# Sixteen of the 32 decode top-k rounds moved behind the state-space groups, and the attention gates put ahead of the attention branch

## The chip, the cores and the metric

One NeuronCore of a Trainium2 chip runs the whole kernel. The metric is the device time of one execution in microseconds (us): before the change 1763.58 us, the median of 3 runs (1763.26 to 1765.01). The engines are called PE (TensorE), DVE (VectorE), ACT (ScalarE), POOL (GpSimd) and SP (SyncE, whose queue issues almost all loads and stores).

## The reference, cut to what matters

One decoder layer is computed for 512 new positions of a prompt and for 8 sampled tokens ("decode"), everything in float32. The 520 rows go through the layer side by side, so each dense tile covers both parts.

```python
q, k, v, iq, ik, iw, z, xbc, dt, ga, gm = split(rmsnorm(x) @ w_in)
# decode: per sampled token, scores over 2048 cached keys and the new one
idx = top_k(scores, 256)                 # 8 rows of 2049 scores, 256 picked from each
k_sel, v_sel = cache_k[page, row], cache_v[page, row]
attn_o = softmax(q @ k_sel) @ v_sel
ssm_o  = gated state-space branch, 8 groups of heads
mix = sigmoid(ga) * (attn_o @ w_attn_br) + sigmoid(gm) * (ssm_o @ w_ssm_br)
x = x + mix @ w_out ;  x = x + ffn(rmsnorm(x)) ;  y = rmsnorm(x)
```

## The kernel before, in words

**Dense tiles.** Every matrix product is cut into tiles of 128 output columns by 520 rows (two halves of 260). `dense(pe, n, pair, lhs, rhs)` makes tile number n; it first waits until ACT has read tile n - 2 (`dense_read`), since two tiles share four banks of the accumulator memory, and it counts `dense_done` when it is done. The trace records two matmul instructions for each call, so a tile over 8 blocks of weights has 32 records and one over 16 blocks has 64. All these matmuls carry line L351. Weights come through a ring of six 1 MB slots; the SP queue fills them in an order written out by hand, and each `load` waits for the tile that frees its slot. The tables `F_...` say how many loads a slot has had before a use.

**Order by hand.** Each engine has its own program, written out as straight code, with semaphores between them. Nothing is planned at run time; an engine that waits holds everything behind it in its own program.

**The state-space groups.** Eight groups run in a loop (`group`, PE L932, ACT L1268, DVE L1622). PE threads the input-projection tiles of the next group between the small matmuls of this one. DVE does the convolution taps (L1635), the SiLU (L1642), the decode state (L1672 to L1686), then per chunk c = 0 to 3 the update of the state hT (copy at L1697 for c = 0, decay at L1699 and addition at L1702 after it), and last the group's output Y (L1709 to L1717). PE's `step_y(g, c)` (L923 to L929) needs the hT of the chunk before (`h_done`), and the masked decay matrices M and Cx of its own chunk, which ACT makes from `step_a` and POOL multiplies (L1907, L1910). `spread_norm` (L387) needs the reciprocals of DVE (L401), which come after the SiLU and a root on ACT (L395).

**The decode top-k.** A round takes the eight largest of 2049 scores on eight partitions: `max` (L1596), `max_index` (L1601), `match_replace` that cuts them out (L1603), and a copy of the indices into `sel_idx` (L1605). 256 indices need 32 rounds. `top(g, *pieces)` puts twelve pieces, four rounds, into each of the eight groups: piece 0 after the reciprocals (so behind `recip_norm`), pieces 1 and 2 after xw, 3 to 8 after the mask CBm, 9 and 10 after the hT copy of c = 0, 11 after the update of c = 1.

**The last group and the tail.** In group 7 six gate tiles of the state-space branch (`last_tile`) take the place of the next group's projection; their tanh goes to `gates_ahead`. After the group, PE's order is: `sbr(0, 0)`, `sbr(0, 1)`; two transposes of `sel_idx` (L995, "positions"), which wait for all 32 rounds; `sbr(1, 0)`, `sbr(1, 1)`, `sbr(2, 0)`; the key stage (below); `sbr(2, 1)`; two transposes of the logits (L1031); the fourth pair of gate tiles of the branch (N_SBR + 12, + 13); `sbr(3, 0)`, `sbr(3, 1)`; transposes of the probabilities (L1041, L1042); two attention-gate tiles; the value stage (64 records of four columns, L1056); then attention-branch and attention-gate tiles in turn by pairs; then the output projection (L1062 and below), the second norm and the FFN. An `sbr` tile has 16 blocks, a gate or attention tile 8.

**Positions, keys, values.** When ACT has read the transposed positions (L1358), DVE turns them into row numbers `gidx` in six small operations (L1751 to L1758). POOL then gathers 16 times 128 rows of keys, and after `mixed` has reached 4 (four sbr tiles gated) 16 times 128 rows of values, by indirect DMA (L1929), both into `KV` in the work area. In the key stage PE transposes the keys of a token (L1012, four), ACT copies them (L1366), and PE makes the logits (L1024), token by token with two buffers; the first copy stands in ACT's program behind the read of `sbr(2, 0)` (L1351).

**Gating.** ACT reads a finished sbr tile into `mix` (L1351, halved), and DVE multiplies by one plus the tanh of its gate (`gated`, L1734), counting `mixed`. An attention tile is read to `stage` (L1387), gated (L1790) and added to `mix` (L1794).

Of the kernel before, what the change touches and what calls it, by code (L numbers as in the profile page):

```python
# [26 lines left out]
P = 128  # L27
D = 1024
SEQ = 512
NB = 8  # L30
# [46 lines left out]
def build(nc, x_prompt, x_sample, cache_k, cache_v, cache_idx_k, state_ssm, state_conv, page_table,  # L77
# [5 lines left out]
    with ExitStack() as ctx:  # L83
# [189 lines left out]
        KV, da = W(da, 2, 16, 256)  # L273
# [36 lines left out]
        N_ATT, N_OUT, N_FFN, N_DOWN, N_END = 86, 102, 110, 154, 162  # L310
# [3 lines left out]
        F_SBR = [10, 2, 8, 2, 2, 2]  # L314
        F_ATT = [13, 5, 9, 4, 4, 3]
        F_OUT = [15, 6, 10, 5, 5, 5]
        F_FFN = [15, 7, 11, 6, 6, 5]
        F_DOWN = [21, 12, 16, 6, 6, 11]
# [122 lines left out]
        def _(sp):  # L441
# [156 lines left out]
            freed = ((N_SBR + 14, None), (None, None), (N_SBR + 16, None), (N_ATT + 2, N_ATT + 4))  # L598
            for it in range(4):
                load(sp, ATT_SLOTS[it][0], w_block(w_in, C_GA + it * 256), freed[it][0])  # L600
                load(sp, ATT_SLOTS[it][1], w_block(w_attn_br, it * 256), freed[it][1])
            for u in range(4):
                load(sp, OUT_SLOTS[u], w_block(w_out, 256 * u), N_ATT + 6 + 2 * u)
            for it in range(2):
                n = N_ATT + 14 if it == 0 else N_OUT + 2
                load(sp, FFN_SLOTS[it][0], w_block(w_ffn_gate, it * 256), n)
                load(sp, FFN_SLOTS[it][1], w_block(w_ffn_up, it * 256), n + 2)
# [28 lines left out]
        def _(pe):  # L636
# [197 lines left out]
            def last_tile(i, k0=0, k1=KT):  # L834

                s, j = GM_SLOTS[i // 2], i % 2
                if j == 0 and k0 == 0:
                    pe.wait_ge(w_in_slot[s], 16 * (F_SBR[s] + 1))
                dense(pe, N_SBR + i, j, block_of(s, j), xns, k0=k0, k1=k1)
# [142 lines left out]
            def sbr(it, j):  # L982
                slots = SBR_SLOTS[it]
                for s in slots:
                    pe.wait_ge(w_in_slot[s], 16 * (F_SBR[s] + (2, 1, 3, 2)[it]))
# [11 lines left out]
            sbr(1, 0)  # L997
            sbr(1, 1)
            sbr(2, 0)
# [7 lines left out]
            def turn_keys(b):  # L1007
                if b >= 2:
                    pe.wait_ge(S("KT_ready"), b - 1)
                for o in range(2):  # L1010
                    for kv in range(2):
                        mm = pe.transpose(ps[:, 4 + b % 2, (2 * o + kv) * P:(2 * o + kv + 1) * P],  # L1012
                                          KV[:, 0, NB * o + b, kv * P:(kv + 1) * P], ident)
# [14 lines left out]
            sbr(2, 1)  # L1028
# [4 lines left out]
            pe.wait_ge(w_in_slot[GM_SLOTS[3]], 16 * (F_SBR[GM_SLOTS[3]] + 1))  # L1033
            for j in range(2):
                dense(pe, N_SBR + 12 + j, j, block_of(GM_SLOTS[3], j), xns)
            sbr(3, 0)
            sbr(3, 1)

# [5 lines left out]

            for it in range(4):
                ga_slot, at_slot = ATT_SLOTS[it]
                pe.wait_ge(w_in_slot[ga_slot], 16 * (F_ATT[ga_slot] + it // 3 + 1))
                for j in range(2):
                    dense(pe, N_ATT + 4 * it + j, j, block_of(ga_slot, j), xns)
                if it == 0:  # L1050
                    pe.wait_ge(S("decode_read"), PTD_READY)
                    pe.wait_ge(S("values_in"), 16 * 16)
                    for b in range(NB):
                        for kv in range(2):
                            for o in range(2):
                                mm = pe.matmul(ps[:, 5, 8 * b + 4 * kv:8 * b + 4 * kv + 4],  # L1056
                                               KV[:, 1, NB * o + b, kv * P:(kv + 1) * P],
                                               pTd[:, o, b, 4 * kv:4 * kv + 4], start=(o == 0), stop=(o == 1))
                    mm.then_inc(S("tensor_mark"), 1)
                    pe.wait_ge(S("vector_mark"), DO_READY)  # L1060
                pe.wait_ge(w_in_slot[at_slot], 16 * (F_ATT[at_slot] + it // 3 + 1))
                for j in range(2):  # L1062
                    dense(pe, N_ATT + 4 * it + 2 + j, j, block_of(at_slot, j), [uT[:, k, :] for k in range(KT)])

            for u in range(4):
                pe.wait_ge(w_in_slot[OUT_SLOTS[u]], 16 * (F_OUT[OUT_SLOTS[u]] + 1))
# [51 lines left out]
        def _(act):  # L1118
# [221 lines left out]
            def gate_tile(n, j, free):  # L1340
# [4 lines left out]
                act.activation(two(gate[:, j, :]), tile_out(j), ACT.Tanh, scale=0.5).then_inc(S("dense_read"), 1)  # L1345
# [8 lines left out]
            act.wait_ge(S("dtop_kept"), 4 * NG + OPEN)  # L1354
            sbr(0, 0)
            sbr(0, 1)
            act.wait_ge(S("tensor_mark"), POS_TURNED)
            act.activation(pos, ps[:, 4, 0:16], ACT.Copy).then_inc(S("decode_read"), 1)  # L1358
            sbr(1, 0)
            sbr(1, 1)  # L1360
            sbr(2, 0)
# [5 lines left out]
            sbr(2, 1)  # L1367
# [5 lines left out]
            for j in range(2):  # L1373
                gate_tile(N_SBR + 12 + j, j, 5 + j)
            sbr(3, 0)
            sbr(3, 1)
# [3 lines left out]
            for it in range(4):  # L1380
                for j in range(2):
                    gate_tile(N_ATT + 4 * it + j, j, 8 + 2 * it + j - 1)
                for j in range(2):
                    act.wait_ge(S("dense_done"), N_ATT + 4 * it + 3 + j)
                    if it:
                        act.wait_ge(S("mixed"), 8 + 2 * it + j - 1)
                    act.activation(two(stage[:, j, :]), tile_out(j), ACT.Copy, scale=0.5).then_inc(S("dense_read"), 1)  # L1387
# [47 lines left out]
        def _(v):  # L1435
# [151 lines left out]
            def top(g, *pieces):  # L1587


                best, row = dm8[0:NB, :], smp[0:NB, :]  # L1590
                for piece in pieces:
                    r = piece // 3
                    if piece % 3 == 0:
                        v.wait_ge(S("dtop_cut"), 4 * g + r + OPEN)
                        v.sem_inc(S("pad"), 1)
                        v.max(best, row).then_inc(S("dtop_max"), 1)  # L1596
                    elif piece % 3 == 1:
                        v.wait_ge(S("dtop_max"), 4 * g + r + 1)
                        v.wait_ge(S("dtop_kept"), 4 * g + r + OPEN)
# [22 lines left out]
            def group(g, prev, more):  # L1622
# [68 lines left out]
                for c in range(4):  # L1691
# [11 lines left out]
                    if c == 0:  # L1703
                        top(g, 9, 10)
# [286 lines left out]
```

## Time and profile before

| | |
|---|---|
| median of 3 runs, no profile | 1763.58 us |
| span of the profiled execution | 1790.0 us |
| PE busy in that span | 1685.6 us (94%) |
| DVE busy | 764.1 us (43%) |
| ACT busy | 400.6 us (22%) |
| POOL busy | 217.7 us (12%) |
| mean granted clock of TensorE over the span | 0.956 |

The span is that of the one profiled execution, from its first to its last instruction; no separate device time of that execution is given. It is 26.4 us longer than the median of the runs without a profile. A busy time sums an engine's instructions; a wait stands in brackets ahead of the instruction that it holds, with what released it. The granted clock is 1.00 at 2.4 GHz and 0.50 at 1.2 GHz; a value between is a mean over a stretch.

### The profile page before, as it was taken

To read this page: it belongs to the slowest core of one execution; us is meant where nothing else is said; L and a number is where in the kernel's file an instruction comes from. 1 tells how busy PE (TensorE), PEld (TensorE's weight loads), DVE (VectorE), ACT (ScalarE), POOL (GpSimd) and SP (SyncE) were. 2 spreads that over 40 slices of the span, in tenths; PEclk is the share of its full clock that TensorE was granted. 3 is DMA by queue.
4 is the path that set the end of the run, shared out by engine and by line. 5 is a ranking of instruction groups with operands and counts; after the bars stand their busy time and mean duration, and the time that the engine had idled before them with its cause. 6 is when DMAs were issued, how large, how long until landed. Compare 5 with 4: busy or idle time off the path is not lost. (4 is left out here: it accounts for less than half of the span.)

```text
span 1790.0 us, 21883 instructions
## 1 busy us (share of the span) xinstructions
PE 1685.6 (94%) x8411; PEld 1430.7 (80%) x8411; DVE 764.1 (43%) x1192; ACT 400.6 (22%) x855; POOL 217.7 (12%) x224
## 2 busy tenths in 40 slices
PE   6998998999999999999889799999999999999997
PEld 5886876887777778878768688888788888888886
DVE  3314886179989999898871000001120101000002
ACT  3013236224334342243320010000211111110002
POOL 1000110024122231241221500000000000000000
PEclk8998989999999999999999879899999999999997
DMA  6111122223313313221224404122212222221201
GB/s 196 47 36 48 47 66 79 72 68 83 95 54 97 97 54 96 56 72 47 78 71 139 123 1 141 48 71 83 82 48 71 83 81 70 70 65 56 92 0 48
DMA packets 153482, 131.12 MB, mean 73 GB/s; under 512 B 11410, under 2 KB 149938, under 8 KB 153410
## 3 DMA queue, kind: packets, MB, share of 16 engines
q1 hardware_dynamic: 150610, 121.93, 22.6%
q0 software_dynamic: 2816, 8.39, 1.6%
q8 instruction: 42, 0.69, 0.2%
q14 instruction: 14, 0.11, 0.0%
HBM read 117.26 MB, written 13.27 MB: 73 GB/s over the span
## 5 line engine op out<-in xcount | busy, mean ns | idle before, releaser
L351 PE MATMUL ps<-xn,ring 128*128 128x260 f32 x4160 | 945.4, 387 | 7.6 <-DVE xn L434 3.3
L351 PEld LDWEIGHTS ps<-xn,ring 128*128 128x128 f32 x4160 | 789.4, 191 | 134.2 <-issue 3.8
L351 PE MATMUL ps<-work,ring 128*128 128x260 f32 x960 | 210.7, 382 | 0.0
L351 PEld LDWEIGHTS ps<-work,ring 128*128 128x128 f32 x960 | 182.4, 190 | 28.0
L351 PE MATMUL ps<-ssm_o,ring 128*128 128x260 f32 x512 | 120.9, 399 | 2.8 <-issue 2.8
L351 PEld LDWEIGHTS ps<-ssm_o,ring 128*128 128x128 f32 x512 | 102.2, 200 | 20.4 <-issue 3.4
L1800 DVE TENSOR_TENSOR xT<-xT,work 128x520 f32<-128x520 f32 x16 | 11.2, 700 | 192.3 <-ACT work L1398 192.3
L1907 POOL TENSOR_TENSOR ring<-ring 128x512 f32<-128x512 f32 x32 | 40.5, 1265 | 331.8 <-ACT ring L1261 331.8
L1814 DVE SCALAR_TENSOR_TENSOR work<-work 128x520 f32 (+1 forms) x22 | 15.4, 700 | 145.9 <-ACT work L1413 145.9
L1596 DVE MAX8 work<-work 8x8 f32<-8x2049 f32 x32 | 72.8, 2273 | 0.6
L1601 DVE FIND_INDEX8 dix<-work 8x8 uint32<-8x2049 f32 x32 | 72.8, 2274 | 0.0
L1603 DVE MATCH_REPLACE8 work<-work 8x2049 f32<-8x2049 f32 x32 | 72.5, 2266 | 0.0
L1818 DVE TENSOR_TENSOR work<-work 128x520 f32 (+1 forms) x22 | 15.4, 700 | 130.8 <-ACT work L1417 130.8
L1635 DVE SCALAR_TENSOR_TENSOR work<-work 128x512 f32<-128x512 f32 x96 | 67.0, 769 | 7.3 <-ACT work L1271 7.3
L1734 DVE SCALAR_TENSOR_TENSOR work<-work 128x520 f32<-128x520 f32 x8 | 5.6, 700 | 136.7 <-ACT work L1351 114.5
L351 PE MATMUL ps<-uT,ring 128*128 128x260 f32 x256 | 59.6, 395 | 0.4 <-DVE uT L1784 0.4
L351 PEld LDWEIGHTS ps<-uT,ring 128*128 128x128 f32 x256 | 50.4, 198 | 8.7 <-DVE uT L1784 0.5
L1257 ACT ACTIVATE ring<-ps,work 128x128 f32<-128x128 f32 x128 | 36.5, 367 | 79.3 <-PE ps L910 79.3
L1398 ACT ACTIVATE work<-ps 128x520 f32<-128x520 f32 x16 | 9.7, 603 | 194.4 <-PE ps L351 194.4
L1231 ACT ACTIVATE work<-ps 128x520 f32<-128x520 f32 x32 | 18.2, 593 | 129.1 <-PE ps L351 129.1
L1790 DVE SCALAR_TENSOR_TENSOR work<-work 128x520 f32<-128x520 f32 x8 | 5.6, 700 | 91.8 <-ACT work L1387 91.8
L1417 ACT ACTIVATE work<-ps 128x520 f32<-128x520 f32 x22 | 13.3, 604 | 134.8 <-PE ps L351 134.8
(299 smaller groups left out, 1711.6 us busy)
## 6 DMA issues: line engine op xcount, KB each, us to landing
ring<-in_w_in SPq DMA_DIRECT2D x34, 1024.0 KB, 5.3
ring<-in_w_ffn_gate SPq DMA_DIRECT2D x11, 1024.0 KB, 5.3
ring<-in_w_ffn_up SPq DMA_DIRECT2D x11, 1024.0 KB, 5.3
ring<-in_w_in SPq DMA_DIRECT2D x16, 512.0 KB, 5.3
work<-in_state_ssm SPq DMA_DIRECT2D x16, 512.0 KB, 6.3
out<-work SPq DMA_DIRECT2D x16, 512.0 KB, 4.0
ring<-in_w_ssm_br SPq DMA_DIRECT2D x8, 1024.0 KB, 6.5
ring<-in_w_ffn_down SPq DMA_DIRECT2D x8, 1024.0 KB, 5.1
```

What stands on the lines that cost most here:

```text
L351: mm = pe.matmul(ps[0:m, 2 * pair + h, 0:TH], lhs[k], rhs[k][:, h * TH:(h + 1) * TH], start=(k == 0), stop=(k == len(lhs) - 1))
L1231: act.activation(two(raw[:, i, 3:T + 3]), tile_out(i % 2), ACT.Copy).then_inc(S("dense_read"), 1)
L1257: act.activation(M2[:, c % 2, r * P:(r + 1) * P], abc[:, r * P:(r + 1) * P], ACT.Relu, scale=-1.0, bias=atg[:, c, r:r + 1]).then_inc(S("E_ ...
L1417: act.activation(two(stage[:, j, :]), tile_out(j), ACT.Copy).then_inc(S("dense_read"), 1)
L1596: v.max(best, row).then_inc(S("dtop_max"), 1)
L1601: v.max_index(dix[:], best, row).then_inc(S("dtop_index"), 1)
L1603: v.match_replace(row, best, row, -3.3e38).then_inc(S("dtop_cut"), 1)
L1635: v.scalar_tensor_tensor(xc[:, i, 0:SEQ], raw[:, i, t:t + SEQ], cw[:, 5 * i + t:5 * i + t + 1], xc[:, i, 0:SEQ], ALU.mult, ALU.add).then_i ...
L1800: v.tensor_tensor(xT[:, n, :], xT[:, n, :], stage[:, n % 2, :], ALU.add).then_inc(S("res_added"), 1)
L1814: v.scalar_tensor_tensor(hs[j], gate[:, j, :], 1.0, hs[j], ALU.add, ALU.mult).then_inc(S("silu_h"), 1)
L1818: v.tensor_tensor(hs[j], hs[j], stage[:, j, :], ALU.mult).then_inc(S("hid_ready"), 1)
L1907: g.tensor_tensor(m, m, CBm[:, c:c + 1, :].broadcast_to((P, 4, P)), ALU.mult).then_inc(S("M_ready"), 1)
```

## The change

The top-k is split: each group keeps two rounds (one around the reciprocals and xw, one behind CBm), and the other 16 stand on DVE after the last group, two at a time, with the gating of one sbr tile behind each pair but the last. On PE all four sbr pairs and the last pair of gate tiles run first, then the positions are transposed; the attention gates are computed ahead into their own buffer `gates_att`, five tiles ahead of the key stage, one behind it, one behind the logits' transposes and one behind the probabilities'; the value stage follows; then the eight attention-branch tiles without a gate between. The values are gathered into the area of `ssm_o`, which is free only after the last sbr tile (N_SBR + 16), so POOL waits for that and not for `mixed`. The ring slots and SP's order of loads follow the new order. The same products and sums are computed.

Buffers and ring slots:

```diff
-        KV, da = W(da, 2, 16, 256)
+        keys, da = W(da, 16, 256)
+        da += 4096
+        gates_att, o3 = O(0, KT, T)
+        vals, o3 = O(o3, 16, 256)
...
-        SBR_SLOTS = [(0, 1), (3, 4), (0, 1), (3, 4)]
-        GM_SLOTS = [0, 1, 2, 5]
-        ATT_SLOTS = [(5, 0), (1, 2), (3, 4), (5, 0)]
+        SBR_SLOTS = [(0, 1), (3, 4), (2, 5), (1, 3)]
+        GM_SLOTS = [0, 1, 2, 0]
+        GA_SLOTS = [4, 2, 5, 0]
+        ATT_SLOTS = [1, 3, 4, 5]
```

SP's loads behind the second sbr pair's (`load_ga`, `load_att` and `load_out` load one slot each, after the tile named):

```diff
-            load(sp, GM_SLOTS[3], w_block(w_in, C_GM + 768))
-            load_sbr(2, (N_SBR + 8, None))
-            load_sbr(3, (N_SBR + 10, None))
...
+            load_sbr(2, (N_SBR + 6, None))
+            load(sp, GM_SLOTS[3], w_block(w_in, C_GM + 768), N_SBR + 8)
+            load_sbr(3, (None, N_SBR + 10))
...
+            load_ga(0, None)
+            load_ga(1, N_SBR + 12)
+            load_ga(2, None)
+            load_ga(3, N_SBR + 14)
+            load_att(0, N_SBR + 16)
+            load_att(1, None)
+            load_att(2, N_GA + 2)
+            load_out(1, N_GA + 4)
+            load_att(3, N_GA + 6)
+            load(sp, FFN_SLOTS[0][1], w_block(w_ffn_up, 0), N_GA + 8)
+            load_out(0, N_ATT + 2)
+            load_out(2, N_ATT + 4)
+            load_out(3, N_ATT + 6)
```

PE, after the last group (the transposes, the key stage and the value stage between these lines stay as they were, apart from `keys` and `vals` for `KV`):

```diff
+            def ga(it, j):
+                s = GA_SLOTS[it]
+                if j == 0:
+                    pe.wait_ge(w_in_slot[s], 16 * (F_GA[it] + 1))
+                dense(pe, N_GA + 2 * it + j, j, block_of(s, j), xns)
...
-            sbr(0, 0)
-            sbr(0, 1)
-
-            pe.wait_ge(S("dtop_kept"), 4 * NG + OPEN)
+            for it in range(3):
+                sbr(it, 0)
+                sbr(it, 1)
+            pe.wait_ge(w_in_slot[GM_SLOTS[3]], 16 * (F_GM[3] + 1))
+            for j in range(2):
+                dense(pe, N_SBR + 12 + j, j, block_of(GM_SLOTS[3], j), xns)
+            sbr(3, 0)
+            sbr(3, 1)
+
+            pe.wait_ge(S("dtop_kept"), ROUNDS + OPEN)
...
-            sbr(1, 0)
-            sbr(1, 1)
-            sbr(2, 0)
+            for it in range(2):
+                ga(it, 0)
+                ga(it, 1)
+            ga(2, 0)
...
-            sbr(2, 1)
+            ga(2, 1)
...
+            ga(3, 0)
...
+            ga(3, 1)
...
             for it in range(4):
...
+                att(it, 0)
+                att(it, 1)
```

ACT reads in the order of PE's tiles; its wait for the gating is kept for the second pair only:

```diff
             def sbr(it, j):
                 act.wait_ge(S("dense_done"), SBR_TILES[it] + 1 + j)
-                if it:
-                    act.wait_ge(S("mixed"), 2 * it)
+                if it == 1:
+                    act.wait_ge(S("mixed"), 2)
...
+            def ga(it, j):
+                gate_tile(N_GA + 2 * it + j, j, gates_att[:, 2 * it + j, :])
```

DVE, in the group and after the last one (`top_max`, `top_index` and `top_cut` are the three parts of a round with the same instructions and waits as before):

```diff
-                top(g, 1, 2)
+                top_index(GROUP_ROUNDS * g)
+                top_cut(GROUP_ROUNDS * g)
...
-                top(g, 3, 4, 5, 6, 7, 8)
+                top_max(GROUP_ROUNDS * g + 1)
+                top_index(GROUP_ROUNDS * g + 1)
+                top_cut(GROUP_ROUNDS * g + 1)
...
-                    if c == 0:
-                        top(g, 9, 10)
-                    if c == 1:
-                        top(g, 11)
...
+            done = GROUP_ROUNDS * NG
+            for n in range(done, ROUNDS):
+                top_max(n)
+                top_index(n)
+                top_cut(n)
+                if n % 2 and n < ROUNDS - 1:
+                    gated((n - done) // 4, (n - done) // 2 % 2)
+
...
-            gated(1)
-            gated(2, 0)
+            gated(3, 1)
```

POOL:

```diff
                 if kind:
-                    g.wait_ge(S("mixed"), 4)
+                    g.wait_ge(S("dense_done"), N_SBR + 16)
...
-                        g.indirect_dma_start(KV[:, kind, c, :], None, rows,
+                        g.indirect_dma_start((vals if kind else keys)[:, c, :], None, rows,
```

## Rows read from the trace of the kernel before

**Rows 1.** The page: its first line, the span of the profiled execution.

```profile
span 1790.0 us, 21883 instructions
```

**Rows 2.** PE's waits, whole span: total us, times, longest.

```profile
PE ps L387 <- DVE rt L401: 23.3, 11, 3.1
PE ps L923 <- DVE work L1702: 11.9, 9, 1.8
PE ps L1024 <- ACT work L1366: 9.8, 1, 9.8
...
PE ps L351 <- issue: 2.8, 4, 1.1
```

**Rows 3.** One pass of the group loop: length, busy us of each engine, granted clock, DMA.

```profile
504.68:575.90 71.22, 66.75 (x387) 56.27 (x386) 64.57 (x76) 24.99 (x58) 19.43 (x18) 0.98 0.28 78
```

**Rows 4.** DVE in order of time, the pass before: start, us, instruction, [idle before].

```profile
489.02 0.40 DVE L1697 COPY work<-ps 128x256 f32<-128x256 f32 x1
...
494.51 0.42 DVE L1702 TENSOR_TENSOR work<-work,ps 128x256 f32<-128x256 f32 x1
...
498.49 0.42 DVE L1702 TENSOR_TENSOR work<-work,ps 128x256 f32<-128x256 f32 x1
...
500.85 0.42 DVE L1699 TENSOR_TENSOR work<-work 128x256 f32<-128x256 f32 x1 [0.70 <-PE ps L929]
```

**Rows 5.** PE in order of time, the same pass.

```profile
489.62 0.45 PE L923 MATMUL ps<-ring,xdt 128*64 128x128 f32 x4
...
496.11 0.45 PE L923 MATMUL ps<-ring,xdt 128*64 128x128 f32 x4
...
497.19 0.70 PE L929 MATMUL ps<-ring 128*128 128x256 f32 x2
499.06 0.45 PE L923 MATMUL ps<-ring,xdt 128*64 128x128 f32 x4 [1.18 <-DVE work L1702]
```

**Rows 6.** DVE in order of time: two rounds' starts in group 7.

```profile
903.56 2.27 DVE L1596 MAX8 work<-work 8x8 f32<-8x2049 f32 x1
...
910.76 2.28 DVE L1596 MAX8 work<-work 8x8 f32<-8x2049 f32 x1
```

**Rows 7.** POOL, DVE and PE in order of time, end of group 7.

```profile
925.65 1.25 POOL L1910 TENSOR_TENSOR ring<-ring,work 128x512 f32<-128x512 f32 x1
927.29 0.42 DVE L1702 TENSOR_TENSOR work<-work,ps 128x256 f32<-128x256 f32 x1
927.86 0.70 PE L923 MATMUL ps<-ring,xdt 128*64 128x128 f32 x4 [1.83 <-DVE work L1702]
```

**Rows 8.** The chain that ended last: start us, us, what.

```profile
941.95 29.90 PE ps L351 x128
...
1066.72 42.08 PE ps L351 x192
```

**Rows 9.** DVE, POOL, ACT and PE in order of time, positions to key stage.

```profile
973.14 0.17 DVE L1751 TENSOR_SCALAR work<-work 128x16 f32<-128x16 f32 x1
975.24 1.01 POOL L1929 DMA_INDIRECT work<-in_cache_k,gidx  x1 [38.47 <-DVE gidx L1758]
...
989.46 0.60 ACT L1351 ACTIVATE work<-ps 128x520 f32<-128x520 f32 x1 [16.90 <-remote]
990.09 0.70 DVE L1734 SCALAR_TENSOR_TENSOR work<-work 128x520 f32<-128x520 f32 x1 [15.13 <-ACT work L1351]
...
1020.71 1.09 PE L1012 MATMUL ps<-cst,work 128*128 128x128 f32 x8
1029.49 0.60 ACT L1351 ACTIVATE work<-ps 128x520 f32<-128x520 f32 x1 [22.30 <-issue]
```

**Rows 10.** Groups of POOL: the gathers of keys and of values.

```profile
L1929 POOL DMA_INDIRECT work<-in_cache_k,gidx x16 | 15.6, 972 | 43.0 <-DVE gidx L1758 38.5 <-issue 4.6
L1929 POOL DMA_INDIRECT work<-in_cache_v,gidx x16 | 15.1, 945 | 17.4 <-DVE work L1734 12.8 <-issue 4.6
```

**Rows 11.** DMA queue of 1000 to 1035 us: packets, MB, share of 16 engines.

```profile
q8 instruction: 1, 0.02, 0.2%
```

More of the change, by code:

```diff
@@ L1344, in gate_tile @@
                     act.wait_ge(S("mixed"), free)
-                act.activation(two(gate[:, j, :]), tile_out(j), ACT.Tanh, scale=0.5).then_inc(S("dense_read"), 1)
+                act.activation(two(dst), tile_out(j), ACT.Tanh, scale=0.5).then_inc(S("dense_read"), 1)
             def sbr(it, j):
                 act.wait_ge(S("dense_done"), SBR_TILES[it] + 1 + j)
-                if it:
-                    act.wait_ge(S("mixed"), 2 * it)
+                if it == 1:
+                    act.wait_ge(S("mixed"), 2)
                 act.activation(two(mix[:, 2 * it + j, :]), tile_out(j), ACT.Copy, scale=0.5).then_inc(S("dense_read"), 1)
+            def ga(it, j):
+                gate_tile(N_GA + 2 * it + j, j, gates_att[:, 2 * it + j, :])
             act.wait_ge(S("ssm_ready"), 2 * NG)
-            act.wait_ge(S("dtop_kept"), 4 * NG + OPEN)
-            sbr(0, 0)
-            sbr(0, 1)
+            for it in range(3):
+                sbr(it, 0)
+                sbr(it, 1)
+            for j in range(2):
+                gate_tile(N_SBR + 12 + j, j, gate[:, j, :], 5 + j)
+            sbr(3, 0)
+            sbr(3, 1)
             act.wait_ge(S("tensor_mark"), POS_TURNED)
             act.activation(pos, ps[:, 4, 0:16], ACT.Copy).then_inc(S("decode_read"), 1)
-            sbr(1, 0)
-            sbr(1, 1)
-            sbr(2, 0)
+            for it in range(2):
+                ga(it, 0)
+                ga(it, 1)
+            ga(2, 0)
             for b in range(NB):
@@ L1372, in _ @@
                            accum_out=dsum).then_inc(S("decode_read"), 1)
[L1373 to L1376, printed above, removed]
+            ga(3, 0)
             act.wait_ge(S("tensor_mark"), DP_TURNED)
             act.activation(pTd.rearrange("p o b h -> p (o b h)"), ps[:, 4, 0:128], ACT.Copy).then_inc(S("decode_read"), 1)
[L1380 to L1387, printed above, removed]
+            ga(3, 1)
+            for n in range(KT):
+                act.wait_ge(S("dense_done"), N_ATT + n + 1)
+                if n >= 2:
+                    act.wait_ge(S("mixed"), KT + n - 1)
+                act.activation(two(stage[:, n % 2, :]), tile_out(n % 2), ACT.Copy, scale=0.5).then_inc(S("dense_read"), 1)
             def residual(n0, before, i):
@@ L1585, in _, with top_max, top_index, top_cut @@
             v.wait_ge(S("cwg_ready"), 12)
[L1587 to L1599, printed above, removed]
-                        v.sem_inc(S("pad"), 1)
-                        v.max_index(dix[:], best, row).then_inc(S("dtop_index"), 1)
-                    else:
-                        v.match_replace(row, best, row, -3.3e38).then_inc(S("dtop_cut"), 1)
-                        v.wait_ge(S("dtop_index"), 4 * g + r + 1)
-                        v.tensor_copy(sel_idx[0:NB, bass.ds(32 * g + 8 * r, 8)], dix[:]).then_inc(S("dtop_kept"), 1)
+            def top_max(n):
+                v.wait_ge(S("dtop_cut"), n + OPEN)
+                v.sem_inc(S("pad"), 1)
+                v.max(dm8[0:NB, :], smp[0:NB, :]).then_inc(S("dtop_max"), 1)
+            def top_index(n):
+                v.wait_ge(S("dtop_max"), n + 1)
+                v.wait_ge(S("dtop_kept"), n + OPEN)
+                v.sem_inc(S("pad"), 1)
+                v.max_index(dix[:], dm8[0:NB, :], smp[0:NB, :]).then_inc(S("dtop_index"), 1)
+            def top_cut(n):
+                v.match_replace(smp[0:NB, :], dm8[0:NB, :], smp[0:NB, :], -3.3e38).then_inc(S("dtop_cut"), 1)
+                v.wait_ge(S("dtop_index"), n + 1)
+                v.tensor_copy(sel_idx[0:NB, bass.ds(8 * n, 8)], dix[:]).then_inc(S("dtop_kept"), 1)
             def z_gate(g):
```

131 lines of the change are left out of this document (61 added, 70 removed).

## The prediction, made before the change was run

> **What bounds the kernel now.** I read the views in this order: the span of the page, PE's waits, one pass of the group loop engine by engine, then the orders of time of the loop, of the end of group 7 and of the tail. The profiled execution spans 1790.0 us [rows 1], 26.4 us more than the median of the runs without a profile, 1763.58. I make the sum as a difference on the profiled span and add it to the median; that the 26.4 us may lie just where the difference is made is one of the doubts below.
>
> PE bounds the kernel. A pass of the group loop takes 71.22 us and PE is busy for 66.75 of them, at a granted clock of 0.98. DVE is busy for 64.57 us, which looks close to a second bound [rows 3]. The question is which of PE's waits would end earlier if DVE had less to do. Over the whole span PE waits 23.3 us in 11 places for the reciprocals (L401), 11.9 us in 9 places for the state hT (L1702), once 9.8 us for a copy by ACT in the key stage, and stops four times, 2.8 us in all, for nothing that the profile names [rows 2].
>
> **The loop: two rounds fewer in each group.** Take the pass before the one of rows 3. The first hT is there at 489.02 + 0.40 = 489.42 and PE takes it at 489.62; the second at 494.93 and PE takes it at 496.11 [rows 4, 5]. Both come behind top-k pieces and both are in time, the first by only 0.2 us. The third is at 498.49 + 0.42 = 498.91 and PE has waited 1.18 us for it, to 499.06. But the product that it adds leaves PE only at 497.19 + 0.70 = 497.89, and no round stands between the two [rows 4, 5]. The fourth update again starts when PE's product lands (0.70 us idle behind L929, at 500.85) [rows 4], so Y and the start of the next group are paced by PE as well. The 3.1 us wait for the reciprocals comes at the end of taps, SiLU and ACT's root, all of which follow Y; the piece of a round that stands there comes after the reciprocals, before and after the change. So in groups 0 to 6 I cost the two removed rounds, 2 x 7.20 = 14.4 us of DVE per group (a round starts 7.20 us after the one before it [rows 6]), at nothing gained: they are hidden behind PE's projection tiles. What they leave is idle DVE time.
>
> **The end of group 7.** Here no projection tile follows, and the last two chunks run back to back. PE starts the last one at 927.86 after 1.83 us of waiting for hT, at 927.29 + 0.42; DVE was late with the update before it because of a round. POOL's last product for the same chunk ends at 925.65 + 1.25 = 926.90 [rows 7] and does not move, since it hangs on ACT and PE. With a hand-over of 0.1 us PE can start at 927.0. **Gain 0.85 us.**
>
> **The tail: will 16 rounds fit?** The first sbr pair takes 29.90 us from 941.95, and 192 records take 42.08, which is 14.03 us for an sbr tile and 7.01 for a tile of eight blocks [rows 8]. In the new order PE makes three pairs, the two gate tiles and sbr(3, 0) in 29.90 + 4 x 14.03 + 14.03 + 14.03 = 114.1 us. In that time DVE has 14 rounds and six gatings, 14 x 7.20 + 6 x 0.70 = 105.0 us [rows 6, 9]. They must start no later than 9 us after the first sbr tile; they wait only for the last norm. So DVE is ahead there, and then waits: `gated(3, 0)` stands ahead of rounds 30 and 31 and needs the read of that tile. From the end of sbr(3, 0): 0.63 us until the gating starts (from 989.46 to 990.09), 0.70 for it [rows 9], and 14.4 for two rounds, 15.7 us. PE has 14.03 us of sbr(3, 1) to cover it. **Loss 1.7 us**, a new wait of PE ahead of the transposes of the positions. I add 0.3 us for the clock and the hand-over. Bounds: 0, if the last tile's cover were longer by two small things, and 2.2 if the clock then falls, because the first sbr pair, which runs after such waits, took 29.90 instead of 28.06 us [rows 8], 1.84 us more.
>
> **Key and value gathers.** From the first operation on the positions to the first gather 2.10 us pass (973.14 to 975.24) [rows 9]. 16 gathers take 15.6 + 4.6 = 20.2 us of POOL [rows 10]. Both sets now follow each other: the tile that frees the values' buffer is done by then. Counted from the positions' transposes, keys are issued by 0.6 + 2.1 + 20.2 = 22.9 us (0.6 for the copy and hand-overs is an estimate), values by 43 us. PE has five gate tiles, 35.1 us, ahead of the key stage: 12 us to spare, enough for the last gather to land. The values are needed after the key stage and two more gate tiles, beyond 65 us. Cost 0. The softmax of the logits had one cover of 42 us and now has a gate tile of 7.01; its work is a copy, seven small DVE operations and one exponential, which I cost at nothing. If the cover failed, the excess would fall on PE one for one.
>
> **Loads.** SP's order frees at most two slots at once, and each slot is filled at least one unit of 14 us ahead of use. The two loads behind N_SBR + 16 meet the first key gathers; before, the two behind the first sbr pair did. Cost 0. PE's products are the same in number and shape, so they cancel. SP itself never becomes late, since the loads behind each of its waits are for later tiles.
>
> **The hold of ACT.** While keys were gathered, ACT read sbr(1, 0) at 989.46, and while values were gathered it read sbr(2, 0) only at 1029.49, although PE had gone on to the key stage at 1020.71. The key stage then stood for 9.8 us [rows 2, 9]. The page calls these "remote" and "issue": nothing in the program released them. In the new order the value gathers run from about 23 to 43 us behind the transposes, and the key stage starts at 35, again inside them. I leave the hold as it is: 9.8 us before and after.
>
> **Sum:** - 0.85 + 1.7 + 0.3 = + 1.15 us, so a span of 1791.2 us and a time of 1764.7 us. A measurement of this kernel can tell about 0.2%, 3.5 us, from no change.
>
> **A rule beside the hold.** In the stretch of 1000 to 1035 us one page of instructions of 16 KB was fetched [rows 11]. The Trainium skill, "Runtime: NRT & Kernel Launch", section on the mechanics of instruction fetch, says that each sequencer streams its program in 16 KiB blocks through a DMA queue of its own, mostly hidden. By that rule an engine whose page boundary falls into a burst of gathers can be held, and the edit moves such boundaries. The trace shows the page and the hold in one stretch, but not whose page it was.
>
> **Rivals.**
> First, faster: ACT's hold at the key stage goes. ACT's program is changed in the very place where it stood, and only one load of 1 MB falls into the value gathers instead of two. Then the 9.8 us are saved, and up to 2 us of the slow clock behind them: - 9.8 + 1.15 = - 8.7, about 1755 us, at best 1752.9. Against it: the hold lay beside gathers, and they still lie beside the key stage. If the 26.4 us between span and median contain the hold, the runs without a profile have nothing to save.
>
> Second, faster: DVE was the bound of the loop after all. For it: 64.57 busy of 71.22 us, and a spare of 0.2 us at the first hT. In runs without a profile PE might be quicker to that point. If the hT waits of 11.9 us halve, the result is - 6 + 1.15, about 1758.7 us. Against: rows 4 and 5, where the product that is waited for comes late from PE itself.
>
> Third, slower: ACT's hold moves into the key gathers and meets shorter tiles. ACT was not seen between the first key gather at 975.24 and 989.46, 14.2 us [rows 9], when an sbr tile of 14.03 us covered it. A gate tile covers 7.01 us, and tile n + 2 needs the read of tile n. If ACT stands for those 14.2 us again, from 2.7 us behind the transposes to 16.9, the read of the first gate tile ends at 17.5, where PE has two tiles done at 14.0. That is 3.5 us of PE idle, and with the 1.15 it gives 1768.2 us. It decides from 11 us of hold on. Against: PE reached the end of that tile only at 986, so 3.4 us of the 14.2 are a hold for certain.
>
> Fourth: the change does not do what it says. DVE may lose the rounds' time elsewhere, if a round beside nothing took longer than 7.20 us. Up to 14 rounds there are 7 us of slack, so only rounds 30 and 31 count; this ends within the forecast.
>
> **How the numbers follow.** The forecast, no change that can be measured: 0.47. The first rival 0.24, the second 0.08, other mishaps of a gain 0.01: faster 0.33. The third 0.15, and 0.05 that the new wait is some us longer with the clock down behind it: slower 0.20. The forecast alone would give 1761.5 to 1767.1. The first rival lies at 1753 to 1755 and the third at 1768, so the range that holds 8 in 10 is 1753.0 to 1769.0. The predicted time is the likeliest case's, 1764.7 us.
>
> **What the profile after would show.** A pass of the loop stays at 71.2 us, with PE's hT wait of 1.2 and its reciprocal wait of 3.1 us in each, while DVE's busy time falls by some 14 us. The last chunk of group 7 starts behind POOL and not behind DVE. DVE idles ahead of `gated(3, 0)` for several us, and PE waits 1.5 to 2 us ahead of the positions' transposes, released by the cast of the last round. The key stage starts 35 us behind the positions' transposes, some 85 us later than before, and a hold of 8 to 10 us stands ahead of its first logits. I am wrong if the loop's pass gets shorter, if that hold is gone from the runs, if PE stands between gate tiles, or if it waits for keys, values or weights in the ring.

## The result, and the profile after

The changed kernel took 1773.19 us (median of 20 executions, 1769.48 to 1775.11), the kernel before, measured beside it, 1765.25 us (20 executions: 19 of them from 1763.12 to 1771.41, and one of 5967.45 that no trace here explains and that does not move the median). The ratio is 1.004, with a 95% interval of 1.003 to 1.005: **slower by 0.4%, some 8 us**. The forecast was no change that can be measured, and the time lies above the range.

Most parts of the schedule came as forecast. First the page, then PE's waits (total us, times, longest), which answer to [rows 1, 2]:

```profile
span 1772.7 us, 21861 instructions
```

```profile
PE ps L395 <- DVE rt L409: 21.7, 11, 3.1
PE ps L947 <- DVE work L1738: 7.8, 7, 1.2
...
PE ps L387 <- POOL work L1908: 3.1, 1, 3.1
PE ps L947 <- POOL ring L1944: 3.0, 1, 3.0
```

One wait for hT of at most 1.2 us is left for each of the seven passes, and the last chunk of group 7 waits for POOL, no longer for DVE. The 9.8 us behind ACT and the four stops without a cause are gone. (A second profile of the kernel before, e1 below, does not have them either.) A stretch of 72 us, which is a pass within 1 us, answers to [rows 3] (length, busy us of PE, PEld, DVE, ACT and POOL, granted clock, DMA):

```profile
504.00:576.00 72.00, 67.50 (x394) 56.94 (x393) 51.68 (x67) 25.76 (x59) 19.57 (x19) 0.98 0.28 77
```

DVE is busy for 51.7 us instead of 64.6, and PE gained nothing by it, as forecast. DVE in order of time around the last two rounds (start, us, instruction, [idle before]):

```profile
1056.74 0.70 DVE L1765 SCALAR_TENSOR_TENSOR work<-work 128x520 f32<-128x520 f32 x1 [8.79 <-ACT work L1384]
1057.36 2.28 DVE L1627 MAX8 work<-work 8x8 f32<-8x2049 f32 x1
...
1071.56 0.15 DVE L1638 CAST work<-dix 8x8 f32<-8x8 uint32 x1
```

DVE was ahead, stood 8.8 us for the read of sbr(3, 0), and ended round 31 at 1071.71. So PE waits for it. PE in order of time, tail of the changed kernel, answers to [rows 8, 9]:

```profile
942.20 85.82 PE L359 MATMUL ps<-ssm_o,ring 128*128 128x260 f32 x384
...
1071.77 0.29 PE L1038 MATMUL ps<-cst,work 8*128 8x8 f32 x2 [1.67 <-DVE work L1638]
1071.99 35.33 PE L359 MATMUL ps<-xn,ring 128*128 128x260 f32 x160
...
1107.46 1.09 PE L1056 MATMUL ps<-cst,work 128*128 128x128 f32 x8
1108.80 1.05 PE L1068 MATMUL ps<-work 128*128 128x4 f32 x8 [0.25 <-ACT work L1407]
...
1111.47 0.95 PE L1068 MATMUL ps<-work 128*128 128x4 f32 x8
1112.28 0.94 PE L1056 MATMUL ps<-cst,work 128*128 128x128 f32 x4
1113.01 1.71 PE L1068 MATMUL ps<-work 128*128 128x4 f32 x8
...
1123.65 10.16 PE L359 MATMUL ps<-xn,ring 128*128 128x260 f32 x32
1133.65 0.38 PE L1075 MATMUL ps<-cst,work 128*64 128x128 f32 x2
...
1148.58 9.23 PE L1089 MATMUL ps<-xdt,ssm_o 128*128 128x4 f32 x64
1158.25 2.10 PE L359 MATMUL ps<-uT,ring 128*128 128x260 f32 x4 [0.43 <-DVE uT L1819]
...
1217.12 33.26 PE L359 MATMUL ps<-work,ring 128*128 128x260 f32 x151
```

The new wait is 1.67 us. The five gate tiles behind it take 35.33 us with no stop. Then, 5 us into the key stage, eight records of four columns that took 0.95 us take 1.71, though PE stands nowhere: TensorE's clock has gone from 2.4 to 1.2 GHz. It is still there when the next tile starts, 10.0 us to the start of L1075 where 7.01 is the full rate. By the same columns as above, the granted clock of the key stage:

```profile
1107.00:1124.00 17.00, 16.75 (x101) 16.24 (x100) 0.17 (x1) 5.27 (x9) 5.92 (x7) 0.66 0.20 59
```

Whether that is dearer than before cannot be read from the rows ahead of the prediction, where the key stage stood behind a hold of 9.8 us. So the first question was what the kernel before does when nothing disturbs it.

### The profile page after: what moved, and what is told of

Same layout as the page of the kernel before. It is cut to its first block and busy times, and to the rows that moved or that the text cites. A ratio compares the mean times of both kernels' runs of the same rounds, so it can differ in the third digit from the quotient of the medians.

```text
span 1772.7 us, 21861 instructions
## 1 busy us (share of the span) xinstructions
PE 1681.0 (95%) x8411; PEld 1426.5 (80%) x8411; DVE 767.6 (43%) x1192; ACT 401.1 (23%) x855; POOL 217.5 (12%) x224
## 5 line engine op out<-in xcount | busy, mean ns | idle before, releaser
L359 PE MATMUL ps<-ssm_o,ring 128*128 128x260 f32 x512 | 114.0, 386 | 0.0
L359 PEld LDWEIGHTS ps<-ssm_o,ring 128*128 128x128 f32 x512 | 98.3, 192 | 15.3
L1735 DVE TENSOR_TENSOR work<-work 128x256 f32<-128x256 f32 x24 | 18.0, 750 | 93.5 <-PE ps L953 93.5
L934 PEld LDWEIGHTS ps<-work,gs 32*128 32x128 f32 x256 | 30.8, 186 | 9.1 <-issue 8.1
```

What stands on the lines that cost most here:

```text
L359: mm = pe.matmul(ps[0:m, 2 * pair + h, 0:TH], lhs[k], rhs[k][:, h * TH:(h + 1) * TH], start=(k == 0), stop=(k == len(lhs) - 1))
L934: mm = pe.matmul(ps[:, 4, r * P:(r + 1) * P], gs[:, r * P:(r + 1) * P], acT[0:32, c * P:(c + 1) * P], start=True, stop=True)
L1735: v.tensor_tensor(hT.rearrange("p (r q) -> p r q", q=64), hT.rearrange("p (r q) -> p r q", q=64), ealast[:, :, c:c + 1].broadcast_to((P, 4 ...
```

## The experiments

"Tail" below is the time from the first sbr record to the first record of the output projection, which holds all that the change moved on PE behind the groups. Each stage is counted from its first record to the first of the next; where a gate or projection tile is threaded in, "with tile" stands. The ratio is worked out from all the executions of the two kernels that ran side by side; it is not the quotient of two medians of this table.

| run | median us | ratio to before, 95% | key stage | value stage | tail |
|---|---|---|---|---|---|
| before, once more (e1) | 1763.51 | 0.9989 (0.9976 to 1.0001) | 10.90 | 12.01 | 266.63 |
| the change | 1773.19 | 1.004 (1.003 to 1.005) | 16.19 | 9.67 | 274.92 |
| the change, once more (e4) | 1771.75 | 1.0035 (1.0022 to 1.0048) | 16.18 | 9.66 | 274.92 |
| gate late (e2) | 1765.95 | 1.0003 (0.9992 to 1.0015) | 15.27 | 10.36 | 270.77 |
| rounds in groups (e3) | 1767.12 | 1.0006 (0.9993 to 1.0019) | 11.42 | 9.74 | 268.51 |
| longer wait (e5) | 1775.77 | 1.0052 (1.0030 to 1.0074) | 16.59 | 10.05 | 278.76 |
| keys threaded (e6) | 1766.41 | 1.0007 (0.9995 to 1.0019) | 18.24 with tile | 11.74 | 268.58 |
| gate late, both threaded (e7) | 1758.81 | 0.9962 (0.9950 to 0.9975) | with tile | with tile | 260.99 |
| the same again (e10) | 1758.04 | 0.9951 (0.9932 to 0.9969) | with tile | with tile | 260.99 |
| before, values threaded (e8) | 1756.73 | 0.9954 (0.9936 to 0.9973) | 10.91 | with tile | 260.34 |
| before, both threaded (e9) | 1757.93 | 0.9945 (0.9924 to 0.9966) | with tile | with tile | 260.59 |
| before, two blocks more (e11) | 1773.48 | 1.0049 (1.0032 to 1.0065) | 17.11 | 11.75 | 276.48 |
| before, four blocks more (e12) | 1771.28 | 1.0030 (1.0016 to 1.0045) | 15.21 | 11.49 | 277.03 |

### The kernel before again, the gate behind the rounds, all rounds in the groups

The first run changes nothing. The second takes the wait of 1.67 us away:

```
-                if n % 2 and n < ROUNDS - 1:
+                if n % 2 and n < ROUNDS - 3:
...
+            gated(3, 0)
             gated(3, 1)
```

The third leaves only the tail's new order: all 32 rounds are back in the groups, and behind the last group DVE has the gatings alone.

```
-        GROUP_ROUNDS, ROUNDS = 2, TOPK // 8
+        GROUP_ROUNDS, ROUNDS = 4, TOPK // 8
...
+                top_max(GROUP_ROUNDS * g + 2)
+                top_index(GROUP_ROUNDS * g + 2)
+                top_cut(GROUP_ROUNDS * g + 2)
...
+                    if c == 0:
+                        top_max(GROUP_ROUNDS * g + 3)
+                        top_index(GROUP_ROUNDS * g + 3)
+                    if c == 1:
+                        top_cut(GROUP_ROUNDS * g + 3)
...
+            for n in range(7):
+                gated(n // 2, n % 2)
```

> The kernel before, unchanged, profiled again. The profile on record spans 1790.0 us, 26 us more than the runs without a profile, and shows ACT held for 9.8 us ahead of the key stage and PE stopped for 2.8 us during the gathers. Theory C (the profiled execution was disturbed): the span is near 1762 us, the hold and the stops are gone, and what the change costs can be read as a difference of stages; the key and value stages then decide. Rival H (the holds are a part of the program): the span is again near 1790 us with the hold of 9 to 10 us.

> The changed kernel with the gating of the seventh sbr tile put behind the last two rounds, so that these no longer wait for that tile. DVE then ends its rounds near 1063 us of the span and PE finds them done at 1070. Theory W (the new wait of 1.7 us ahead of the positions' transposes is what costs, directly and through the clock behind it): 2 to 8 us faster than the changed kernel. Theory K (the cost lies in how the stages of small matmuls and the tiles around them stand to the clock): 1.7 us faster at most, about 1771.5 us, and still slower than before by 5 us or more.

> The changed kernel with all 32 rounds back in the groups and the new order of the tail kept; nothing stands behind the last group but the gatings. Theory W: it comes near the time of before. Theory K (the order of the tail costs, not the rounds): 0 to 1.5 us faster than the changed kernel, since the wait of 1.7 us goes and 0.9 us at the end of group 7 come back, and slower than before by 5 us or more.

**e1** gives the profile that the prediction had not: a span of 1761.7 us instead of 1790.0. PE in order of time, undisturbed tail of before:

```profile
940.40 29.75 PE L351 MATMUL ps<-ssm_o,ring 128*128 128x260 f32 x128
970.09 0.29 PE L995 MATMUL ps<-cst,work 8*128 8x8 f32 x2
970.30 42.35 PE L351 MATMUL ps<-ssm_o,ring 128*128 128x260 f32 x192
...
1012.79 1.09 PE L1012 MATMUL ps<-cst,work 128*128 128x128 f32 x8
1014.13 1.05 PE L1024 MATMUL ps<-work 128*128 128x4 f32 x8 [0.25 <-ACT work L1366]
...
1021.92 1.90 PE L1024 MATMUL ps<-work 128*128 128x4 f32 x16
1023.69 14.27 PE L351 MATMUL ps<-ssm_o,ring 128*128 128x260 f32 x64
1037.80 0.38 PE L1031 MATMUL ps<-cst,work 128*64 128x128 f32 x2
...
1094.81 11.57 PE L1056 MATMUL ps<-xdt,work 128*128 128x4 f32 x64
1106.82 16.22 PE L351 MATMUL ps<-uT,ring 128*128 128x260 f32 x64 [0.43 <-DVE uT L1784]
...
1207.03 33.26 PE L351 MATMUL ps<-work,ring 128*128 128x260 f32 x151
```

The key stage waits 0.25 us, not 9.8, the whole of it is at the full clock, and the tile behind pays nothing. Its granted clock is 1.00 where the changed kernel had 0.66:

```profile
1012.00:1024.00 12.00, 11.75 (x103) 11.10 (x103) 0.83 (x2) 5.28 (x9) 6.17 (x7) 1.00 0.31 87
```

With it the tails can be compared (the last line of each order of time starts the output projection). The change adds 274.92 - 266.63 = 8.29 us: 1.67 for the wait; 16.19 - 10.90 = 5.29 in the key stage; 2.89 in the tile behind it (10.00 less 7.03, against 14.11 less 14.03); 9.67 - 12.01 = - 2.34 in the value stage; and 0.75 in the attention tiles behind that. These make 8.26. So 6.6 of the 8.3 us are the same work done at another clock, and 1.7 are the wait. (The spans differ by 11.0 us; the other 2.7 lie ahead of the first sbr tile and behind the attention branch, where the code is the same or nearly so.)

**e2** has no wait, and its key stage still loses the clock, a little later. Tail - 4.2 us against the change, in the median - 7.2. In its profile the first sbr record also came 4.7 us earlier, at 937.51, behind the same instructions of PE: the granted clock over 862 to 945 us was 0.94, where the change had 0.88. That start varies from 937.51 to 942.45 over the runs, so differences of the size of the forecast gain in group 7 can't be read from a single profile. **e3** has the same tail order as the change and keeps the clock almost to the end of the key stage; the fall then comes in the last records, and the tile behind pays in full:

```profile
1113.99 0.95 PE L1068 MATMUL ps<-work 128*128 128x4 f32 x8
1114.81 0.63 PE L1056 MATMUL ps<-cst,work 128*128 128x128 f32 x4
1115.28 2.42 PE L1068 MATMUL ps<-work 128*128 128x4 f32 x16
1117.56 10.09 PE L359 MATMUL ps<-xn,ring 128*128 128x260 f32 x32
```

So the new tail order alone does not set the price. The same instructions of PE in the same order gave key stages of 16.2, 15.3 and 11.4 us.

### A longer wait, and the change once more

To see what the wait itself costs, e5 puts one more search of the maximum, over the same 2049 scores, ahead of the last round; its result is not used.

```
+                if n == ROUNDS - 2:
+                    v.wait_ge(S("dtop_cut"), n + 1 + OPEN)
+                    v.sem_inc(S("pad"), 1)
+                    v.max(m8[0:NB, 0, :], smp[0:NB, :])
```

> The changed kernel, unchanged. The runs so far put it 8 us above the kernel before, and the same kernel with the late gating only 1 us above. Theory W2 (the wait of 1.7 us ahead of the positions' transposes, small by itself, is followed by a fall of the clock in the key stage): again 1772 to 1775 us, with the clock at 1.2 GHz from about 5 us into the key stage for some 14 to 17 us. Theory P (where the clock falls differs from load to load, whatever the kernel): the median differs by some us from 1773.2, down to 1766.

> The changed kernel with one more maximum over the 2049 scores (result unused) between the last two rounds: the wait of PE grows from 1.7 to about 4.0 us. Theory W2: slower than the changed kernel by 2.3 us and, if the clock falls at once behind the wait, by 2 to 3 us more. Theory P: by 2.3 us, lost in the scatter of some 4 us between loads.

e4 repeats the stages of the change to 0.01 us. In e5 the wait is longer, and here the clock falls on the tiles behind it:

```profile
1071.73 0.29 PE L1038 MATMUL ps<-cst,work 8*128 8x8 f32 x2 [3.86 <-DVE work L1638]
1071.95 37.02 PE L359 MATMUL ps<-xn,ring 128*128 128x260 f32 x160
```

The wait grew by 2.19 us, the five tiles by 1.69, the tail by 3.84. In these two profiles a wait of 1.67 us cost 1.67 and nothing in the five tiles behind it; one of 3.86 cost nearly half as much again. The key stage lost its clock in both.

### Dense blocks between the tokens

If four-column work loses the clock because nothing dense stands in it, writing one block of a gate tile beside each token must keep it, with no instruction added. e6 does so in the key stage of the change, in place of the tile behind the stage; e7 also in the value stage, with the late gate of e2.

```
                 mm.then_inc(S("dlogits_done"), 1)
-            ga(2, 1)
+                dense(pe, N_GA + 5, 1, block_of(GA_SLOTS[2], 1), xns, k0=b, k1=b + 1)
```

and for e7 besides

```
-            ga(3, 1)
...
             for b in range(NB):
+                dense(pe, N_GA + 7, 1, block_of(GA_SLOTS[3], 1), xns, k0=b, k1=b + 1)
```

> The changed kernel with the gate tile that followed the key stage threaded into it, one of its eight blocks behind each token's logits; same instructions, other order. Theory K (in the stages of four-column matmuls the clock falls, and the dense tile behind them pays on): the clock stays at 2.4 GHz through the key stage, the 5.3 us that this stage and the 3.0 us that the tile behind it lost go, about 8 us faster than the changed kernel, near 1765 us. If the clock's fall comes from the wait ahead, 35 us earlier, the stage still shows a fall and less than 3 us are won.

> The late gating, and both the key stage and the value stage threaded with a gate tile each, one block per token. Theory K: no fall of the clock in either stage; beside the late gating's 1766 us another 6 to 12 us go (the value stage took 9.9 us for 6.9 us of work at 2.4 GHz, the tiles behind it lost 2.2 us, the key stage and the tile behind it 6 us), so 1754 to 1760 us, faster than both kernels. Rival: threading adds a hand-over per token that costs as much as the clock gives; then 1764 to 1768.

e6 in order of time, with its granted clock:

```profile
1111.95 0.60 PE L1056 MATMUL ps<-cst,work 128*128 128x128 f32 x4
1112.39 0.95 PE L1068 MATMUL ps<-work 128*128 128x4 f32 x8
1113.20 1.12 PE L359 MATMUL ps<-xn,ring 128*128 128x260 f32 x4
```

```profile
1107.00:1124.00 17.00, 16.75 (x123) 15.41 (x122) 0.01 (x1) 4.70 (x9) 5.16 (x6) 1.00 0.19 54
```

Stage and tile together take 18.24 us, 0.3 more than the 10.90 of e1 and a tile of 7.03, where the change takes 26.19 (1107.46 to 1133.65). Of the 7.95 us the tail keeps 274.92 - 268.58 = 6.34, since the value stage now pays what it paid in before (11.74 us). The wait of 1.67 us is still there, so it needs no cure to win these back. In e7 both stages are at the full clock (1.00 over 1105 to 1123 and over 1131 to 1146 us), and it is faster than both kernels.

### Is the gain the new schedule's, or the threading's?

The kernel before, with the second attention-gate tile threaded into its value stage (e8), and with sbr(2, 1) threaded into its key stage too, two blocks a token (e9), beside e7 once more (e10):

```
-                for j in range(2):
+                for j in range(2 if it else 1):
                     dense(pe, N_ATT + 4 * it + j, j, block_of(ga_slot, j), xns)
...
                     for b in range(NB):
+                        dense(pe, N_ATT + 1, 1, block_of(ga_slot, 1), xns, k0=b, k1=b + 1)
```

and for e9 besides

```
-            sbr(2, 1)
+                dense(pe, SBR_TILES[2] + 1, 1, block_of(SBR_SLOTS[2][0], 1) + block_of(SBR_SLOTS[2][1], 1),
+                      [ssm_o[:, k, :] for k in range(16)], k0=2 * b, k1=2 * b + 2)
```

> The kernel before with one edit: the second attention-gate tile is written between the tokens of the value stage, one block ahead of each, instead of ahead of it. In the undisturbed trace of before the key stage ran at the full clock and the value stage did not (64 matmuls in 11.57 us, where the threaded stage of the last run took 0.95 us for 8, some 7 in all, and the tile behind it 16.22 us for 64 where 14.1 is the full rate). Theory K (four-column matmuls without dense work between them cost the clock, wherever they stand): value stage and tile at the full clock, 4 to 6.5 us faster than before, about 1758.5. Theory S (the gain of the last run needs the new schedule: the shorter loop passes of VectorE and the rounds in the projection): within 2 us of before.

> As the kernel above, and the second half of the third projection tile pair is also written between the tokens of the key stage, two blocks behind each. Theory K: the key stage of before already ran at the full clock, so nothing more is won on average; within 1.5 us of the kernel above, with less scatter between its executions if a part of these loses the clock in the key stage. Theory S: within 2 us of before. If it is slower than the kernel above by over 2 us, the threading has a price of its own (a wait for the copies of the turned keys).

> The kernel that was faster than both, unchanged, beside the two above on one chip. Theory K alone says that it equals them: about 1758.8, within 1.5 us, since moving the rounds buys nothing once no four-column stage stands alone. If it is faster than them by over 2 us, the moved rounds are worth that much by themselves; if slower, they cost it.

e8 in order of time:

```profile
1080.41 8.16 PE L351 MATMUL ps<-xn,ring 128*128 128x260 f32 x36
1088.41 0.95 PE L1057 MATMUL ps<-xdt,work 128*128 128x4 f32 x8
1089.22 1.12 PE L351 MATMUL ps<-xn,ring 128*128 128x260 f32 x4
...
1102.18 14.29 PE L351 MATMUL ps<-uT,ring 128*128 128x260 f32 x64 [0.43 <-DVE uT L1785]
```

Eight records in 0.95 us, 64 in 7.6 instead of 11.57, and the tile behind in 14.29 instead of 16.22: the tail is 266.63 - 260.34 = 6.29 us shorter. The medians of e8, e9 and e10 lie within 1.3 us of each other, their intervals overlap, and their tails are 260.34, 260.59 and 260.99 us. So once the stages are threaded, the moved rounds and the new order are worth nothing and cost nothing that can be measured, as theory K says. The lowest median is that of the kernel before with one tile moved (e8), but its key stage still stands alone: two of its ten executions took 1765.24 and 1765.40 us, while none of e9 and e10, where both stages are threaded, took more than 1759.5.

### The same order, a little later

What was still open is why before keeps its clock in the key stage and the change does not. Two more dense blocks (e11) or four (e12), computed ahead of the tile in front of the key stage of before and then overwritten, move the stage and alter nothing behind it; ahead of it the stretch of dense blocks gets longer by them:

```
             sbr(1, 1)
+            for s in SBR_SLOTS[2]:
+                pe.wait_ge(w_in_slot[s], 16 * (F_SBR[s] + 3))
+            pe.wait_ge(S("dense_read"), SBR_TILES[2] - 1)
+            for _ in range(2):
+                for h in range(2):
+                    pe.matmul(ps[:, h, 0:TH], block_of(SBR_SLOTS[2][0], 0)[0], ssm_o[:, 0, h * TH:(h + 1) * TH],
+                              start=True, stop=True)
             sbr(2, 0)
```

> The kernel before with two dense blocks more, of the first tile of the third projection pair, computed twice over ahead of that tile (the results are overwritten): 8 matmuls records, 1.8 us at the rate of that tile (42.35 us for 192), and the key stage that much later, everything else as before. Theory O (what stands around the key stage in the old order keeps its clock): 1.8 us slower than before by the sum, key stage 11.1 us. Theory M (the same instructions keep or lose the clock by the moment at which they come, since the tail order of the changed kernel gave a key stage of 16.4, 15.5 and 11.6 us in three kernels): the key stage may lose its clock, 5 us in it and up to 3 behind it, 7 to 10 us slower than before.

> As above with four dense blocks more: 3.5 us by the rate of the tile. Theory O: 3.5 us slower than before, key stage 11.1 us. Theory M: as above, the value stage may also get its clock back (it takes 11.57 us in before and 9.2 in after), so that the sum lies anywhere from no change to 11 us slower; what tells is the length of the two stages in the trace.

e11 in order of time, and its granted clock:

```profile
999.16 1.92 PE L1004 MATMUL ps<-ssm_o,ring 128*128 128x260 f32 x8
1000.91 14.19 PE L351 MATMUL ps<-ssm_o,ring 128*128 128x260 f32 x64
...
1015.24 1.09 PE L1019 MATMUL ps<-cst,work 128*128 128x128 f32 x8
...
1018.77 0.69 PE L1019 MATMUL ps<-cst,work 128*128 128x128 f32 x4
1019.26 1.71 PE L1031 MATMUL ps<-work 128*128 128x4 f32 x8
...
1032.35 16.21 PE L351 MATMUL ps<-ssm_o,ring 128*128 128x260 f32 x64
```

```profile
1015.00:1032.00 17.00, 16.75 (x98) 16.47 (x97) 0.70 (x1) 5.27 (x9) 4.83 (x5) 0.62 0.17 48
```

This is the result of the change in small. Work of 1.75 us made the tail 9.85 us longer: 1.75, 17.11 - 10.90 = 6.21 in the key stage, and 1.94 in the tile behind (16.05 against 14.11). Theory O falls. e12 the same: 3.51 of work, 4.31 and 2.22, in a tail that is 10.40 us longer. So neither the order nor the tiles beside the key stage kept its clock in e1. What differs is when the stage came, and that is the likeliest reason for the change too. Not shown is from what that moment counts: the added blocks also make the dense stretch ahead longer, and no run separates the two.

The kernel before does not always keep its clock either. Of its 29 executions beside e1, 19 took 1762.8 to 1765.7 us with a mean granted clock of 0.965 to 0.967, and ten took 1769.0 to 1772.4 with 0.961 to 0.964. The longer ones are the ones with the lower clock, though the instructions are the same.

## Why the prediction was wrong, step by step

- **The base it stood on.** The prediction named the 26.4 us between span and median as a doubt and then took the profile's tail as it was. Those 26.4 us lay where the difference is made: e1 has neither the hold of 9.8 us, nor the four stops, nor the slow key stage, and its tail is 266.63 us where that of the first profile was 293.86.
- **The step that failed** is in "Loads", "PE's products are the same in number and shape, so they cancel", with "I add 0.3 us for the clock and the hand-over" in "The tail". The same products are the same time only at the same clock. The clock's term was 8.29 - 1.67 = 6.6 us, against 0.3 in the forecast and 2.2 at its upper bound. The chain that ended last of that profile did show a slow key stage, 1.50 us for eight records of four columns (in order of time the same records take 1.71, where e1 has 0.95). It stood behind the hold, and it was taken as the price on both sides:

```profile
1034.43 1.50 PE ps L1024 x8
```

- **The loop**: right. The pass did not change though DVE was relieved of 13 us; two waits, of the same 1.1 and 3.1 us, stayed. In e3, with all rounds back, DVE is busy for 65.2 us of the same 72.
- **The end of group 7**: right in its releaser (POOL), but not seen as a gain: the last chunk started at 928.28 in the changed kernel and at 927.70 in e1. POOL's product of the same chunk ended later too, by 1.7 us. The term of 0.85 us is smaller than the scatter of that start.
- **The wait ahead of the positions**: right, 1.67 us for 1.7, released by the cast of round 31, behind DVE's idle time at `gated(3, 0)`. e2 takes it away.
- **Gathers, loads, softmax**: right at nothing. (Three gate tiles stand between the key stage and the values, not two; it only adds to the cover.) The key gathers began 2.9 us behind the positions' transposes and the value gathers were issued by 1114.8; PE waited for neither, nor for a weight.
- **"The hold of ACT", and the first and third rivals**: both sides rested on it and it was no part of the kernel. In the changed kernel ACT read every gate tile as it was done. The first rival said what would happen then, that the runs without a profile "have nothing to save". The sentence from the Trainium skill, "Runtime: NRT & Kernel Launch", on instruction fetch explained nothing here: undisturbed, there was no hold to explain.
- **The side**: the 0.05 given to "some us longer with the clock down behind it" came nearest, but it put the fall behind the new wait. There it came only when the wait was more than twice as long (e5). In the change it came in a stage with no wait to speak of.

## What to carry to other kernels

Look at the granted clock of every stretch of narrow matmuls that stands alone, also where PE never waits: whether it stays at 2.4 GHz can hang on a shift of 2 us, so an edit elsewhere is paid or rewarded there. Write one dense block between the narrow groups; in the key stage of e6 that cost some 0.3 us, and in the five profiles that have such stages (e6 to e10) every threaded one kept the full clock, wherever it fell. When a profile is much longer than the times without one, take a second before arguing from its rows.

## What was not expected of the hardware

**A busy PE loses its clock.** In the key stage (transposes of 128 columns and matmuls of four, with no wait above 0.25 us) and in the value stage (64 matmuls of four columns in one piece) the granted clock fell to 1.2 GHz: 0.66 over the key stage of the change, 0.62 in e11. By the records PE was busy for 16.75 of those 17.00 us. The Trainium skill, "TensorE: Matmul & The Clock Gate", section on HAM oscillation, lays the falls that it describes to waits for DMA between bursts; by that account neither stage should pay. Here the measurements decide, and they say otherwise. The same page's section on PE-mode transposes says of that mode that it does not count as busy in the same way. The key stage would fit that, though no run took its transposes away; the value stage, which has none, loses the clock as well.

**The price is a matter of the moment.** One order of PE's instructions gave key stages of 16.2, 15.3 and 11.4 us, the other, with two or four blocks ahead of it or none, 17.1, 15.2 and 10.9. Where a program was profiled twice its stages came back: those of the change and its repeat agree to 0.01 us, and so do the key stages of e1 and e8, which are the same up to there. What sets the moment was not settled. Nor was it shown that the executions of the unchanged kernel of about 1770 us (eight of the 20 beside the change took 1768.3 to 1771.4) are ones in which the key stage lost its clock, though the size and the lower mean clock of such executions fit; none of those was profiled.
